# Adaptive modulation summed on VectorE alone and folded by TensorE; own weights loaded in two parts

**Trace summary.** How to read it: one execution, slowest core, us unless ns; L and a number is a source line. 1 busy time by engine, 2 the same in 40 slices (tenths; PEclk the granted TensorE clock), 3 DMA queues, 4 the chain that set the end, 5 groups by cost and what they waited for, 6 DMA issues and landing times.

```text
span 616.7 us, 7888 instructions; the slowest of 8 cores (589.1 to 616.7 us)
## 1 busy us (share of the span) xinstructions
PE 485.9 (79%) x3233; PEld 388.3 (63%) x3233; DVE 438.2 (71%) x588; ACT 211.1 (34%) x285; POOL 178.3 (29%) x101
## 2 busy tenths in 40 slices
PE   7979999999999967987888899891699991333334
PEld 4768888888788866976887799670498660000000
DVE  4466776768889889889988988870298239744445
ACT  2654466456372431431342244460253120100000
POOL 0102001110342623633642666721020006333300
PEclk9989999999999978989998899996899997555555
DMA  8992720650796988887697355997956927999996
GB/s 250 332 336 97 228 108 20 255 200 5 218 327 222 317 255 277 295 290 264 265 341 279 130 205 206 245 127 103 322 175 243 389 110 232 319 341 344 341 360 251
DMA packets 23027, 148.37 MB, mean 241 GB/s; under 512 B 3400, under 2 KB 4680, under 8 KB 5840
## 3 DMA queue, kind: packets, MB, share of 16 engines
q1 hardware_dynamic: 17632, 113.00, 56.5%
q0 software_dynamic: 5072, 33.83, 15.9%
q10 hardware_dynamic: 288, 1.05, 0.6%
HBM read 147.60 MB, written 0.14 MB: 240 GB/s over the span
## 4 chain that ended last, share of the span: by engine, by line
DVE 31%; PE 25%; DMA 23%; issue 7%; ACT 7%; POOL 3%; SPq 3%; DVEq 0%; ACTq 0%; POOLq 0%
PE psum L580 23%; DMA late_slabs<-in_experts,arena 13%; DVE slab_lo L1576 11%; DMA slab_raw<-in_w_in 10%; DVE arena L1895 9%; DVE mixed_lo L1944 5%; ACT slab_hi L1257 5%; PE psum L583 2%; POOL arena L543 2%; DVE arena L1909 1%; ACT arena L1400 1%; DVE hidden L1926 1%; SPq L425 1%; POOL slab_raw L561 1%; SPq L394 1%
## 5 line engine op out<-in xcount | busy, mean ns | idle before, releaser
L1576 DVE TENSOR_TENSOR slab_lo<-slab_raw,slab_hi 128x2048 fp32r<-128x2048 f32 x59 | 152.6, 2605 | 49.3 <-ACT slab_hi L1257 49.3
L580 PE MATMUL psum<-x_parts,slab_hi 128*128 128x256 f32 x704 | 135.1, 294 | 18.1 <-DVE slab_lo L1576 18.1
L1257 ACT ACTIVATE slab_hi<-slab_raw 128x2048 fp32r<-128x2048 f32 x60 | 113.6, 1906 | 69.2 <-DMA slab_raw<-in_w_in 29.4
L580 PE MATMUL psum<-slab_hi,x_parts 128*128 128x512 f32 x400 | 130.3, 398 | 0.6 <-ACT x_parts L1304 0.3
L580 PEld LDWEIGHTS psum<-x_parts,slab_hi 128*128 128x128 f32 x704 | 115.9, 202 | 20.8 <-issue 20.4
L580 PE MATMUL psum<-x_parts,slab_lo 128*128 128x256 f32 x352 | 102.8, 292 | 0.0
L580 PEld LDWEIGHTS psum<-slab_hi,x_parts 128*128 128x128 f32 x400 | 75.5, 189 | 18.2 <-issue 2.1
L553 POOL TENSOR_TENSOR statistics<-statistics,minus_half 128x2 f32<-128x2 f32 (+4 forms) x15 | 21.2, 1416 | 226.4 <-DVE statistics L1584 75.9
L580 PE MATMUL psum<-slab_lo,x_parts 128*128 128x512 f32 x200 | 78.2, 391 | 0.0
L580 PEld LDWEIGHTS psum<-x_parts,slab_lo 128*128 128x128 f32 x352 | 71.0, 202 | 0.0
L529 POOL TENSOR_TENSOR arena<-arena,columns 128x2048 f32<-128x2048 f32 x8 | 35.6, 4445 | 87.5 <-DMA arena<-in_w_ada 87.5
(11 more groups left out here) (289 smaller groups left out, 660.9 us busy)
## 6 DMA issues: line engine op xcount, KB each, us to landing
arena<-in_w_ada SPq DMA_DIRECT2D x24, 1024.0 KB, 9.1
slab_raw<-in_w_gu SPq DMA_DIRECT2D x22, 1024.0 KB, 10.5
slab_raw<-in_w_in SPq DMA_DIRECT2D x15, 1024.0 KB, 11.5
slab_raw<-in_w_down SPq DMA_DIRECT2D x11, 1024.0 KB, 11.1
slab_raw<-in_w_out SPq DMA_DIRECT2D x8, 1024.0 KB, 6.7
late_slabs<-in_w_q_peer SPq DMA_DIRECT2D x8, 1024.0 KB, 13.3
arena<-in_w_own SPq DMA_DIRECT2D x4, 1536.0 KB, 29.4
slab_raw<-in_w_mem_kv SPq DMA_DIRECT2D x4, 1024.0 KB, 9.7
```

Of the source, the lines that this page charges most:

```text
L580: return PE.matmul(out, lhsT, rhs, start=start, stop=stop)
L1257: ACTE.activation(slab_hi[:, slot, :], raw[:, slot, :], ACT.Copy).then_inc(hi_made[slot], 1)
L1576: DVE.tensor_tensor(slab_lo[:, slot, :], raw[:, slot, :], slab_hi[:, slot, :].bitcast(f32), ALU.subtract).then_inc(lo_made[slot], 1)
```

**Old kernel.**

- median of 3 runs: 615.24 us (612.81 to 628.05)
- the profiled execution: 618.04 us; span of its slowest core 616.7 us
- spans of the 8 cores: 589.1 to 616.7 us
- VectorE / TensorE / GpSimd / ScalarE busy: 438.2 / 485.9 / 178.3 / 211.1 us
- DMA: 148.37 MB, mean 241 GB/s
- feed-forward chunks: about 200 to 384 us of the span
- own rows' columns: about 395 to 445 us
- expert gathers: from about 510 us to the end

**Computes.**

```python
mod = jnp.einsum('bd,dm->bm', jax.nn.silu(c), w_ada[l]) + b_ada[l]     # 1024 -> 6 x 1024
shift1, scale1, gate1, shift2, scale2, gate2 = jnp.split(mod[:, None, :], N_MOD, axis=-1)
h = rms_norm(x, g_norm1[l]) * (1 + scale1) + shift1
proj = jnp.einsum('bsd,dn->bsn', h, w_in[l])
... # stick-breaking attention on half of the columns, mLSTM on the others -> mixed
x = x + gate1 * jnp.einsum('bsm,md->bsd', mixed, w_out[l])
h2 = rms_norm(x, g_norm2[l]) * (1 + scale2) + shift2
x = x + gate2 * peer(h2, w_q_peer[l], sub_keys[l], expert_u[l], expert_v[l])   # 8 heads x 16 experts of each token
```

**Change tried.** The six modulation vectors are summed by VectorE alone, group after group, two or three slabs in a chunk, the first slab of a group written without a sum, so that nothing is cleared. The sum over partitions is made by 48 matmuls against a column of ones, 16 ahead of the last feed-forward pieces and 32 behind the first transposes of the next norm. The transposes, halvings and the four spreading matmuls go, and so does a dummy matmul. Two loads of the own weights are issued as soon as the sums are complete, the other two after the fold; TensorE takes them in the order in which they come. The gates are laid out over rows by 16 matmuls against the identity and copied by ScalarE, with no trip through DRAM. Slab `S_KSB + 1` gets its low part from VectorE instead of GpSimd. The activation of the condition is made near the start of the kernel.

```diff
-FF_STAGE, ADA_BY_POOL = 2, 2
+FF_STAGE = 2
+
+ADA_N, ADA_SLOTS, ADA_SLABS = 3, 3, 3 * KT
+ADA_AT = (10240, 6144, 8192)
+ADA_IN_CHUNK = (3, 2, 2, 2, 2, 2, 2, 2, 3, 3, 0)
+
+
+def ada_before(c):
+
+    return 1 + sum(ADA_IN_CHUNK[:c])
+
...
-        ada, ada_raw = carve(0, 3, SLAB), carve(6144, 3, SLAB)
-
-        turned = lambda n: ada[:, 0, :] if n == 2 else ada_raw[:, n, :]
+        ada = carve(0, ADA_N, SLAB)
+        ada_raw = lambda m: carve(ADA_AT[m % ADA_SLOTS], SLAB)
...
+        gate_both = h[:, 0, QUARTER:3 * QUARTER]
...
-            def load_ada(k, ns=range(3)):
-                for n in ns:
-                    if k:
-                        SP.wait_ge(*after(f"ada_summed{n}", k))
-                    src = a["w_ada"].rearrange("n p m -> (n p) m")[(k * 3 + n) * P:(k * 3 + n) * P + P, :]
-                    SP.dma_start(ada_raw[:, n, :], src).then_inc(sem(f"ada_loaded{n}"), 16)
+            def load_ada(m):
+
+                n, k = m // KT, m % KT
+                if m >= ADA_SLOTS:
+                    SP.wait_ge(*after("ada_summed", m - ADA_SLOTS + 1))
+                src = a["w_ada"].rearrange("n p m -> (n p) m")[(k * 3 + n) * P:(k * 3 + n) * P + P, :]
+                SP.dma_start(ada_raw(m), src).then_inc(sem(f"ada_loaded{m % ADA_SLOTS}"), 16)
+
+            def load_own(n):
+
+                ks = slice(n * KT // OWN_LOADS, (n + 1) * KT // OWN_LOADS)
+                SP.dma_start(own_weights[:, ks].rearrange("p k j n -> p k (j n)"), a["w_own"][:, ks]).then_inc(sem(f"own_weights_loaded{n}"), 16)
...
             SP.wait_ge(*after("x_lo_made", x_part(MEMQ, 1, 1)))
-            load_ada(0, (2,))
+            load_ada(0)
             SP.wait_ge(*after("mem_x_lo", TB))
-            load_ada(0, (0, 1))
+            load_ada(1)
+            load_ada(2)
             for n in range(S_FF + 2, S_FF + 6):
                 load(n)
-            load_ada(1, (0,))
+            load_ada(3)
             for n in range(S_FF + 6, S_FF + 9):
                 load(n)
-            load_ada(1, (1, 2))
             for c in range(1, FF_N):
                 n0 = S_FF + 2 + 3 * (c - 1)
-                if c + 1 < KT:
-                    load_ada(c + 1, (0,))
+                for m in range(ada_before(c - 1) + ADA_SLOTS, min(ada_before(c) + ADA_SLOTS, ADA_SLABS)):
+                    load_ada(m)
                 for n in range(n0 + 7, min(n0 + 10, S_KML + 2)):
                     load(n)
-                if c + 1 < KT:
-                    load_ada(c + 1, (1, 2))
+
+            SP.wait_ge(*after("ada_summed", ADA_SLABS))
+            load_own(2)
+            load_own(3)
 
             SP.wait_ge(*after("x_lo_made", x_part(FFN, 1, 1)))
             for to, name in ((wf[:, own_masks_at], "own_masks"), (after_tri, "after"), (valid, "valid"), (wsm2, "w_if")):
                 SP.dma_start(to, a[name]).then_inc(sem("block2_constants_loaded"), 16)
 
-            SP.wait_ge(*after("ada_folded", 15))
-            for n in range(OWN_LOADS):
-                if n == OWN_LOADS - 1:
-                    SP.wait_ge(*after("ada_spread", 1))
-                ks = slice(n * KT // OWN_LOADS, (n + 1) * KT // OWN_LOADS)
-                SP.dma_start(own_weights[:, ks].rearrange("p k j n -> p k (j n)"), a["w_own"][:, ks]).then_inc(sem(f"own_weights_loaded{n}"), 16)
+            SP.wait_ge(*after("ada_columns_made", 2))
+            load_own(0)
+            load_own(1)
...
-                if k == ADA_CLEAR:
-                    POOL.wait_ge(*after("mem_x_lo", TB))
-                    for n3 in range(3):
-                        POOL.memset(ada[:, n3, :], 0.0).then_inc(sem("ada_cleared"), 1)
...
-                    POOL.wait_ge(*after("ada_added", 1))
-                    for n2, m in enumerate((2, 5)):
-                        POOL.dma_start(gate_store[n2].rearrange("(j p) -> p j", p=P),
-                                       cols[:, C_ADA + 8 * m:C_ADA + 8 * m + 8],
-                                       allow_slow_non_contiguous=True).then_inc(sem("gate_columns_stored"), 16)
-                if k == ROWS_CLEAR + 2:
-
-                    POOL.wait_ge(*after("gate_columns_stored", 32))
-                    POOL.wait_ge(*after("x_lo_made", x_part(MIX2, 1, 1)))
-                    for n2, gate_rows_ in enumerate((g1, g2)):
-                        for j in range(QUARTERS):
-                            POOL.dma_start(gate_rows_[of_quarter(j)],
-                                           gate_store[n2:n2 + 1, j * QUARTER:j * QUARTER + QUARTER].to_broadcast([OWN, QUARTER])).then_inc(
-                                sem(f"gate{n2 + 1}_loaded"), 16)
...
-                if k == ADA_CLEAR + 1:
-
-                    n = ADA_BY_POOL
-                    POOL.wait_ge(*after("condition_made", 1))
-                    POOL.wait_ge(*after("ada_cleared", 3))
-                    for kk in range(KT):
-                        POOL.wait_ge(*after(f"ada_loaded{n}", 16 * (kk + 1)))
-                        if kk:
-                            POOL.wait_ge(*after(f"ada_summed{n}", kk))
-                        POOL.tensor_tensor(ada_raw[:, n, :], ada_raw[:, n, :],
-                                           cols[:, C_SC + kk:C_SC + kk + 1].to_broadcast([P, SLAB]), ALU.mult).then_inc(sem("ada_weighted"), 1)
-                        POOL.wait_ge(*after("ada_weighted", kk + 1))
-                        POOL.tensor_tensor(ada[:, n, :], ada[:, n, :], ada_raw[:, n, :], ALU.add).then_inc(sem(f"ada_summed{n}"), 1)
-
-                    folds = 0
-                    for n in range(3):
-                        POOL.wait_ge(*after("ada_turned", n + 1))
-                        if n == 0:
-                            POOL.wait_ge(*after(f"ada_summed{ADA_BY_POOL}", KT))
-                        blocks, width = turned(n).rearrange("p (b j) -> p b j", j=32), 16
-                        while width:
-                            to = blocks[:, :, 0:width] if width > 1 else ada_rows[:, 64 * n:64 * n + 64].unsqueeze(2)
-                            folds += 1
-                            POOL.tensor_tensor(to, blocks[:, :, 0:width], blocks[:, :, width:2 * width], ALU.add).then_inc(
-                                sem("ada_folded"), 1)
-                            POOL.wait_ge(*after("ada_folded", folds))
-                            width //= 2
-
-                    slot = (S_KSB + 1) % NSLOT
-                    POOL.wait_ge(hi_made[slot], (S_KSB + 1) // NSLOT + 1)
-                    POOL.tensor_tensor(slab_lo[:, slot, :], raw[:, slot, :], slab_hi[:, slot, :].bitcast(f32),
-                                       ALU.subtract).then_inc(lo_made[slot], 1)
...
-            PE.wait_ge(*after("ada_folded", 15))
-            PE.wait_ge(*after("ada_fold_made", 1))
-            for q in range(4):
-                ins = mm(ps[:, 7, 0:48], fold[:, 96 - 32 * q:224 - 32 * q],
-                         ada_rows.rearrange("p (j q) -> p q j", q=4)[:, q, :], q == 0, q == 3)
-            ins.then_inc(sem("ada_spread"), 1)
+            def fold_ada(blocks):
+
+                for j in blocks:
+                    ins = mm(ps[:, 7, j:j + 1], ada[:, j // 16, (j % 16) * P:(j % 16) * P + P], ones[:, 0:1])
+                ins.then_inc(sem("ada_columns_made"), 1)
+
+            PE.wait_ge(*after("ada_summed", ADA_SLABS))
+            fold_ada(range(0, 16))
             add_piece(FF_N - 2, 1, 1)
             add_products(FF_N - 1, (1,))
             x_transposes(MIX2, 4, 0)
-            keep_busy(6, 1)
+            fold_ada(range(16, 48))
 
...
-                PE.wait_ge(*after("ada_added", 1))
+                PE.wait_ge(*after("ada_added", 2))
...
-            for k in range(KT):
+            for k in (4, 5, 6, 7, 0, 1, 2, 3):
                 PE.wait_ge(*after(f"own_weights_loaded{k * OWN_LOADS // KT}", 16))
                 for j in range(QUARTERS):
-                    mm(ps[of_quarter(j), 2, 0:3 * P], full[:, k, own_rows], own_weights[:, k, j, :], k == 0, False)
+                    mm(ps[of_quarter(j), 2, 0:3 * P], full[:, k, own_rows], own_weights[:, k, j, :], k == 4, False)
                 for j in range(QUARTERS):
-                    ins = mm(ps[of_quarter(j), 2, 3 * P:4 * P], full[:, k, rows_before], own_weights[:, k, j, 2 * P:3 * P], False, k == KT - 1)
+                    ins = mm(ps[of_quarter(j), 2, 3 * P:4 * P], full[:, k, rows_before], own_weights[:, k, j, 2 * P:3 * P], False, k == 3)
...
+            for n2, m in enumerate((2, 5)):
+                for k in range(KT):
+                    o = 2 * P * n2 + (k % 2) * P
+                    ins = mm(ps[of_quarter(k // 2), 7, o:o + P], cols[:, C_ADA + 8 * m + k:C_ADA + 8 * m + k + 1].to_broadcast([P, OWN]),
+                             ident[:])
+            ins.then_inc(sem("gate_rows_made"), 1)
...
+                if b == 1:
+                    PE.wait_ge(*after("gate_rows_copied", 1))
...
-            for n in range(3):
-                ACTE.wait_ge(*after(f"ada_summed{n}", KT))
...
```

(126 more changed lines are left out.)

**After the run.** Change in run time: -5.1%.

Ten runs of each: median 629.27 us before, 594.91 us after (581.69 to 615.35). In some executions of either kernel the cores of one die show a lower granted clock and the time is some per cent longer, which lifts both medians, so the ratios here compare the other executions alone. The ratio is 0.949, 95% interval 0.9453 to 0.9527: faster, by 31 us on the lowest times of before and after (612.81 and 581.69). The profiled execution's slowest core spans 576.0 us; the eight cores lie between 566.5 and 576.0 us. The slowest spans of the two profiled executions differ by 40.7 us (616.7 and 576.0), more than the times over all runs do.

The account below looks back on a forecast made before the run. VectorE, slowed by GpSimd, was taken to bound the feed-forward loop and DMA the second stretch, with TensorE the limit in both afterwards. Sum: 615 - 17 (loop) - 7 (second stretch) = 591 us, range 578 to 603.

Parts of the forecast that it names:

- the prediction's first step: Feed-forward loop: GpSimd working beside VectorE slows it, two weighted sums taking 8.89 us against 4.53, the 512-element subtraction 4.09 against 0.69.
- 28 from seven chunks: Feed-forward loop: seven chunks save about 4 us each once GpSimd has no large operation left.
- 5 for the two last: Feed-forward loop: the already packed chunks behind the first seven lose about 5 us to their three sums.
- late slabs: Feed-forward loop: 6 us taken off the saving for slabs that land late.
- TensorE's new period: Feed-forward loop: TensorE sets the chunk's period after the change, by its present busy time, at 17.5 to 19 us.
- DMA's room: Feed-forward loop: 279 GB/s at a busy share of 0.86 leaves room to bring five slabs instead of six.
- The sixth slab: Feed-forward loop: rival claim that landing six 1 MB slabs in a chunk instead of five set the old period; no chance given.
- The second stretch: Behind the feed-forward loop: DMA-bound before, TensorE's own work becomes the limit; 7 us net saved.
- 20 less 12 less 2.3: Second stretch: 20 us cut from the 48, against a release 12 us later and a slab subtraction of 2.3 on VectorE.
- the release of the later half of the own weights: Second stretch: the new fold gives its release some 12 us later, after the transposes and 48 small matmuls.
- The split of the own loads: Second stretch: half of the own weights moved ahead of the release, with gate transfers gone, cuts 20 us from the 48.
- The tail: End of the kernel: the tail of expert gathers stays as it was, with no time counted for it.

**Why the prediction of 591 us was right, and which of its terms were not.**

**The cause.** The kernel before lost its time in the feed-forward loop, where VectorE's operations with two SBUF inputs waited for whole GpSimd instructions. With GpSimd's weighted sum cut to one column and nothing else changed, the kernel before took 0.951 of its time, as the kernel with the full change does (0.949), and its feed-forward loop fell from 182.0 to 153.2 us. With GpSimd work that nobody reads put into the kernel after, the loop grew from 146.1 to 170.05 us and the time to 0.984 of before. This was the prediction's first step, and it held: two weighted sums in 4.8 us instead of up to 9.0, the 512-column subtraction ahead of TensorE in 0.69 us instead of 4 to 5.

**The loop's size was mis-sized.** The prediction took 17 us from the loop: 28 from seven chunks, less 5 for the two last, less 6 for late slabs. On core 3 the first seven periods fell from 153.9 to 112.1 us (41.8), the two last grew by 8.8 (from 14.8 and 10.4 to 17.6 and 16.4), and TensorE waited for no late slab: 33 us there, 35.9 us in the median of the cores (182.0 to 146.1). The step that failed is TensorE's new period, put at 17.5 to 19 us from its busy time in chunks with a granted clock of 0.88 to 0.95. Once nothing starved it the clock was 1.00 and the period 14 to 17 us: its busy time in the loop fell from 156.8 to 146.05 us for the same matmuls, beside the 22.3 us of idle time that went. A busy time read in a stretch with a lowered clock is more than the engine needs at the full one.

**DMA's room was overstated.** Five slabs at 17 us took DMA to 0.97 of its time and 323 GB/s. It was enough, but only just: 0.9 MB more in a chunk took the loop to 165 us. The sixth slab was the strongest rival as the old limit, and fails as such: with nearly all of it put back and GpSimd left quiet, the kernel took 0.970 of before, VectorE was as quick as after, and the loop moved 55 MB in less time than the kernel before took for 48.

**The second stretch: the sum was near, the terms were not.** This is the stretch from the last chunk's gate scaling to the gating of the own rows. The prediction took 7 us off, though its own terms give 5.7 (20 less 12 less 2.3); 2.9 came in the median of the cores (103.7 to 100.8 us), and 7.2 between the slowest cores of the two profiled executions (109.6 to 102.4 us). It had the release of the later half of the own weights 12 us later; it came about 20 us later, 27.8 us behind the last gate scaling on core 3 after the change, 7.8 us on core 0 before it. (The old fold on GpSimd ended at 391.8 us by its row, not 391.6; nothing hangs on it.) The 48 fold matmuls were counted in that delay only, and not as time of TensorE: 13.6 us, all on its path, and 11 us at half the clock behind them. This is the term that the prediction put at nothing. With the fold cut to two matmuls the stretch is 86.6 us, 14.2 less, and the kernel takes 563.95 us. The split of the own loads, counted at about 20 us of landing, is worth 6.6 us there and 7.6 us of the time (584.65 against 577.09 us with and without all four behind the fold). Fold and split together would cost 7.6 us (14.2 - 6.6) against a net gain of 2.9; so some 10 us came from elsewhere in the stretch. The removed gate transfers with 4-byte elements, and GpSimd's five halvings per group ahead of the release, are candidates that no run here separates. Nor did TensorE wait on the own weights for 16 us as a rule before: that was core 0; cores 2, 5 and 7 waited 8.8 to 11.6 us, cores 1, 3, 4 and 6 only 0 to 3.4, and reading one core made the stretch look bound by its loads on all.

**The tail was said to stay, and gave 5.2 us back.** The first gather comes 18.4 us behind the gating instead of 16.1, with new waits of TensorE on the query weights (1.2 to 3.5 us by core, none before): they are issued as long ahead of the gating as before (25 us on core 0) but take 13.4 to 17.0 us to land, by core, instead of 9.5 to 15.0. The gathers take 108.2 us instead of 105.3. All cores now begin them within 9 us of each other (458.5 to 467.6 us) where they were spread over 24 (485.7 to 510.1). That the cores now load at the same time is one possible reason for both, and is not shown; the runs do not follow the spread simply either, as in the kernel before with GpSimd's sum cut the gathers begin over 14 us (466.0 to 480.4) and take 108.2 us too. The stretch ahead of the loop, which the prediction left out, gave 2.6 us (199.4 to 196.8).

The forecast of 24 us less, against 31 between the lowest of ten runs each, is thus a loop whose gain was taken at half its size, partly offset by a second stretch that was priced slightly too hopefully and a tail that was not free. The range of 578 to 603 us holds the median of 594.91. That this median lies within 4 us of 591 is luck: the lowest time is 581.69 us, and 0.949 of the 615 us that the sum started from is 584.

**What to carry to other kernels.**

Before giving GpSimd a share of elementwise work, look at what VectorE does beside it: in this kernel every operation there with two SBUF inputs waited for the whole GpSimd instruction in flight, and the small one on TensorE's path was hurt most, by the length of the GpSimd instruction and not by its own. GpSimd's 125 us less of busy time (178.3 to 53.5) took 56 us off VectorE's (438.2 to 381.9), although the third group's sums were moved onto it. Cutting GpSimd's sum alone gave as much time (0.951) as the whole change (0.949), so such a cut is worth a run before the rest is rebuilt. And price matmuls of one output column by a measured record before putting 48 of them on the path; here the wide matmuls behind them ran at the low clock as well.

**What the runs showed of the hardware that was not expected.**

- A 128x512 subtraction on VectorE with both inputs in SBUF takes 0.68 us alone, 1.1 us behind a 128x256 GpSimd instruction that is about to end and 4.09 to 5.12 us (seven chunks of core 3 before) behind a 128x2048 one; its counterpart with a PSUM input takes 0.69 us also with a GpSimd instruction in flight.
- A TensorE stream of one-column matmuls, with no idle time, ends at the low clock: granted clock 0.50 and 512-column matmuls 0.43 us apart behind it, 0.23 before it. With two matmuls in its place the clock stays at 1.00 over the same stretch.
- A core's DMA engines moved 335 GB/s at a share of 1.00 with all eight cores loading the same weights.
